# Column projections without the loop, without layer two's context queries, and with the rotary key taken from the rows product

**Trace summary.** How to read it: one execution, slowest core, us unless ns; L and a number is a source line. 1 busy time by engine, 2 the same in 40 slices (tenths; PEclk the granted TensorE clock), 3 DMA queues, 4 the chain that set the end, 5 groups by cost and what they waited for, 6 DMA issues and landing times. The chain is left out here.

```text
span 4052.0 us, 62489 instructions
## 1 busy us (share of the span) xinstructions
PE 3407.3 (84%) x25372; PEld 2684.7 (66%) x25372; DVE 1909.2 (47%) x2999; ACT 1101.2 (27%) x1926; POOL 1087.4 (27%) x1156
## 2 busy tenths in 40 slices
PE   5988889488978988997894989998679878888688
PEld 3875567366866777886782876666557756766567
DVE  5214542595265654213575214532882544554276
ACT  2002321474122111213412102321671312111251
POOL 2002101342024443223602012102440334442160
PEclk8988999699999999998997899999899989999899
DMA  5011001301012111435835011013102121211483
GB/s 231 3 48 51 7 28 67 89 27 58 25 61 72 55 50 41 129 121 175 287 114 222 15 50 62 8 38 110 47 22 70 47 75 59 59 59 61 152 281 128
DMA packets 200978, 334.38 MB, mean 83 GB/s; under 512 B 23424, under 2 KB 96896, under 8 KB 196992
## 3 DMA queue, kind: packets, MB, share of 16 engines
q1 hardware_dynamic: 171904, 283.34, 21.6%
q10 hardware_dynamic: 28800, 47.20, 3.1%
HBM read 249.45 MB, written 81.00 MB: 82 GB/s over the span
## 5 line engine op out<-in xcount | busy, mean ns | idle before, releaser
L89 PE MATMUL ps<-hh,wh_ds 128*128 128x512 f32 (+1 forms) x1600 | 669.5, 418 | 143.0 <-PEq L78 89.0
L91 PE MATMUL ps<-hh,wl_ds 128*128 128x512 f32 (+1 forms) x1600 | 613.2, 383 | 0.0
L90 PE MATMUL ps<-hl,wh_ds 128*128 128x512 f32 (+1 forms) x1600 | 612.4, 383 | 0.0
L89 PEld LDWEIGHTS ps<-hh,wh_ds 128*128 128x128 f32 x1600 | 317.5, 198 | 234.1 <-issue 118.4
L196 POOL CAST wh_ds<-raw_ds 128x512 fp32r<-128x512 f32 x160 | 103.7, 648 | 1154.4 <-POOLq L78 616.7
L90 PEld LDWEIGHTS ps<-hl,wh_ds 128*128 128x128 f32 x1600 | 318.4, 199 | 59.3 <-issue 13.1
L91 PEld LDWEIGHTS ps<-hh,wl_ds 128*128 128x128 f32 x1600 | 316.7, 198 | 56.7
L183 ACT ACTIVATE out_ds<-ps 128x512 f32<-128x512 f32 (+1 forms) x200 | 110.1, 550 | 539.6 <-PE ps L91 488.7
L1083 DVE TENSOR_REDUCE nmx_d<-ps 128x1 f32<-128x1280 f32 (+1 forms) x144 | 194.3, 1367 | 42.0 <-PE ps L1012 41.5
L198 POOL TENSOR_TENSOR wl_ds<-raw_ds,wh_ds 128x512 fp32r<-128x512 f32 x160 | 207.8, 1299 | 12.8
L1012 PE MATMUL ps<-kk_da,qs_da 128*128 128x512 f32 (+1 forms) x400 | 125.6, 424 | 91.4 <-ACT qk_da L1151 50.3
(11 more groups left out here) (320 smaller groups left out, 7463.5 us busy)
## 6 DMA issues: line engine op xcount, KB each, us to landing
gate_sums<-out_ds ACTq DMA_DIRECT2D x160, 256.0 KB, 2.0
raw_ds<-in_d_wmerge SPq DMA_DIRECT2D x128, 256.0 KB, 2.7
logit_mg<-gate_sums SPq DMA_DIRECT2D x128, 256.0 KB, 5.0
w_mr<-in_d_wmod SPq DMA_DIRECT2D x16, 1536.0 KB, 10.4
R_dr<-decay_rows SPq DMA_DIRECT2D x80, 256.0 KB, 4.3
qk_da<-turned_qk SPq DMA_DIRECT2D x32, 320.0 KB, 7.5
q_raw_da<-turned_qk SPq DMA_DIRECT2D x288, 32.0 KB, 1.8
acc_ou<-merged SPq DMA_DIRECT2D x18, 512.0 KB, 4.5
```

The lines of the kernel that those rows point to most:

```text
L89: pe.matmul(out, w_hi, x_hi, start=first, stop=False)
L90: pe.matmul(out, w_hi, x_lo, start=False, stop=False)
L91: return pe.matmul(out, w_lo, x_hi, start=False, stop=last)
```

**Starting point.**

- median of 3 runs: 4061.99 us (4055.02 to 4063.88)
- span of the profiled execution: 4052.0 us
- TensorE matmul busy: 3407.3 us (84%), 25372 instructions
- VectorE busy: 1909.2 us (47%)
- ScalarE busy: 1101.2 us (27%)
- GpSimd busy: 1087.4 us (27%)
- instruction queues q8 and q14: 274 packets, 3.84 MB

**Computes.**

```python
px_a, px_b, px_c, px_d, px_g = jnp.split(hx @ w_in[l], IN_SPLITS, -1)    # latent rows
pc_a, pc_b, pc_c, pc_d, pc_g = jnp.split(hc @ w_in[l], IN_SPLITS, -1)    # context rows
need_ctx = l < DEPTH - 1
...
cq, ckv, kr = jnp.split(p, [MLA_Q_LORA, MLA_Q_LORA + MLA_KV_LORA], -1)   # 256, 128, 32 columns
q = (rms_norm(cq, q_norm) @ w_uq).reshape(b, t, MLA_HEADS, MLA_NOPE + MLA_ROPE)
kv = (rms_norm(ckv, kv_norm) @ w_ukv).reshape(b, t, MLA_HEADS, MLA_NOPE + MLA_V)
...
yx = sweep_query_blocks(attend(k_all, v_all), qx)        # keys of all 1280 rows
yc = sweep_query_blocks(attend(kc, vc), qc) if need_ctx else None
...
oc_f, sc_f = run_direction(qc, kc, vc, gcx, bcx, s0, 0)  # DeltaNet: the context state is needed
ox_f, _ = run_direction(qx, kx, vx, gx, bx, sc_f, 0)
yc = finish(oc_f + oc_b) if need_ctx else None
```

**Patch.** The project stage takes a list of row chunks for each tile and is written out tile by tile for each engine, with six accumulators in turn, in place of the loop over pairs. In layer two the first two tiles of each branch (the queries) have the two latent chunks alone, and the stages behind them (normalisation, expansion, placing, scaling, convolution) skip the same context columns. Latent attention's fourth tile is gone: its 32 real columns are appended to the weights of the rows product, whose second part is now 304 columns wide, one VectorE copy for each row tile keeps them, and ten TensorE transposes in the expansion put them where the fourth tile was. Three small scratch tiles of the rotation lie in the latents' buffer instead of their own.

```diff
-T_MLA, T_DIFF, T_DN, T_GATE = 0, 4, 8, 14
-
-R_GMLP, R_DV, R_AB, R_COLS = 0, 512, 768, 784
+T_MLA, T_DIFF, T_DN, T_GATE = 0, 3, 7, 13
+
+R_GMLP, R_DV, R_AB, R_KR, R_COLS = 0, 512, 768, 784, 816
...
+def own_rows(l):
+
+    return 0 if l < DEPTH - 1 else CTX
+
+
+def own_chunks(l):
+
+    return [x for x in CHUNKS if x[0] >= own_rows(l)]
...
-def project(nc, m, l, first, tiles, out, chunks, name):
-
-
+def project(nc, m, l, first, spans, out, name):
+
+
+    tiles = len(spans)
...
-        n = len(chunks)
+        BANKS = 6
+        sums = [(j, c, at, width) for j in range(tiles) for c, (at, width) in enumerate(spans[j])]
+        until = [sum(x[0] <= j for x in sums) for j in range(tiles)]
...
-            per = [sum((s * n + c) % 2 == e for s in range(2) for c in range(n)) for e in range(2)]
-            order = [(s, c) for s in range(2) for c in range(n)]
-
-            def nth(s, c):
-
-                return sum((a * n + b) % 2 == (s * n + c) % 2 for a, b in order[:order.index((s, c))])
...
-                for s in range(2):
-                    sp.dma_start(w[:, s], m.d_win[l, first + s]).then_inc(w_in[s], 16)
-                fill.load(sp)
-                if tiles > 2:
-                    with sp.Fori(1, tiles // 2) as i:
-                        for s in range(2):
-                            sp.wait_ge(w_low, i * 2 + (s - 1))
-                            sp.dma_start(w[:, s], m.d_win[l, i * 2 + (first + s)]).then_inc(w_in[s], 16)
-
...
+                for j in range(tiles):
+                    if j == 2:
+                        fill.load(sp)
+                    if j >= 2:
+                        sp.wait_ge(w_low, j - 1)
+                    sp.dma_start(w[:, j % 2], m.d_win[l, first + j]).then_inc(w_in[j % 2], 16)
...
+                def cut(j):
+                    act.wait_ge(w_in[j % 2], 16 * (j // 2 + 1))
+                    if j >= 2:
+                        act.wait_ge(made, until[j - 2])
+                    act.activation(wh[:, j % 2], w[:, j % 2], ACT.Copy).then_inc(w_high, 1)
+
+                cut(0)
+                fill.move(act)
+                for n, (j, c, at, width) in enumerate(sums):
+                    if c == 1 and j + 1 < tiles:
+                        cut(j + 1)
+                    if n % 2 == 0:
+                        act.wait_ge(made, n + 1)
+                        act.activation(out[:, j, at:at + width], m.ps[:, n % BANKS, 0:width], ACT.Copy).then_inc(free_a, 1)
...
+                def cut(j):
+                    dve.wait_ge(w_high, j + 1)
+                    dve.tensor_tensor(wl[:, j % 2], w[:, j % 2], wh[:, j % 2].bitcast(F32), ALU.subtract).then_inc(w_low, 1)
+
+                cut(0)
+                for n, (j, c, at, width) in enumerate(sums):
+                    if c == 1 and j + 1 < tiles:
+                        cut(j + 1)
+                    if n % 2:
+                        dve.wait_ge(made, n + 1)
+                        dve.tensor_copy(out[:, j, at:at + width], m.ps[:, n % BANKS, 0:width]).then_inc(free_d, 1)
...
-                pe.sem_inc(made, 2 * n)
                 fill.tensor(pe)
-                with pe.Fori(0, tiles // 2) as i:
-                    for s in range(2):
-                        pe.wait_ge(w_low, i * 2 + (s + 1))
-                        for c, (at, width) in enumerate(chunks):
-                            e = (s * n + c) % 2
-                            pe.wait_ge(free_d if e else free_a, i * per[e] + (nth(s, c) + 1))
-                            for k in range(KD):
-                                mm = split_products(pe, m.ps[:, s * n + c, 0:width], wh[:, s, k], wl[:, s, k],
-                                                    m.hh[:, k, at:at + width], m.hl[:, k, at:at + width],
-                                                    k == 0, k == KD - 1)
-                            mm.then_inc(made, 1)
+                for n, (j, c, at, width) in enumerate(sums):
+                    if c == 0:
+                        pe.wait_ge(w_low, j + 1)
+                    if n >= BANKS:
+                        pe.wait_ge(free_d if n % 2 else free_a, (n - BANKS) // 2 + 1)
+                    for k in range(KD):
+                        mm = split_products(pe, m.ps[:, n % BANKS, 0:width], wh[:, j % 2, k], wl[:, j % 2, k],
+                                            m.hh[:, k, at:at + width], m.hl[:, k, at:at + width], k == 0, k == KD - 1)
+                    mm.then_inc(made, 1)
...
-                    dve.tensor_copy(m.ab[:, t], m.ps[:, 2 * (t % 2) + 1, BR:BR + 16]).then_inc(kept, 1)
+                    dve.tensor_copy(m.ab[:, t], m.ps[:, 2 * (t % 2) + 1, BR:BR + 16])
+                    dve.tensor_copy(m.kr[:, t], m.ps[:, 2 * (t % 2) + 1, BR + 16:BR + 16 + ROPE]).then_inc(kept, 1)
...
-        steps = [(grp, c) for grp in tiles for c in range(len(chunks))]
+        steps = [(grp, c) for grp in tiles for c in range(len(chunks)) if grp[0] not in short or chunks[c][0] >= own_rows(l)]
...
-        a = sb("a", [P, 512])
-        b = sb("b", [P, 2, 512])
-        perm = sb("perm", [P, P])
+        perm, a, b = spare[:, 0, 0:P], spare[:, 1, 0:512], spare[:, 2, 0:1024].rearrange("p (s c) -> p s c", s=2)
...
         jobs = []
         for at, width in CHUNKS:
+            jobs.append((width, None, [(raw[0:ROPE, 3, at:at + width], slice(0, ROPE))]))
+        for at, width in CHUNKS:
             cols = slice(at, at + width)
-            jobs.append((width, [(wq[:, j, 0:P], raw[:, j, cols]) for j in range(2)], [(qr[:, cols], slice(0, P))]))
+            if at >= own_rows(l):
+                jobs.append((width, [(wq[:, j, 0:P], raw[:, j, cols]) for j in range(2)], [(qr[:, cols], slice(0, P))]))
             for pair in range(HEADS // 2):
                 own = slice(2 * pair * NOPE, 2 * (pair + 1) * NOPE)
                 halves = [slice(a * NOPE, (a + 1) * NOPE) for a in range(2)]
-                jobs.append((width, [(wq[:, j, P:][:, own], raw[:, j, cols]) for j in range(2)],
-                             [(q[0:NOPE, 2 * pair + a, cols], halves[a]) for a in range(2)]))
+                if at >= own_rows(l):
+                    jobs.append((width, [(wq[:, j, P:][:, own], raw[:, j, cols]) for j in range(2)],
+                                 [(q[0:NOPE, 2 * pair + a, cols], halves[a]) for a in range(2)]))
                 jobs.append((width, [(wkv[:, own], raw[:, 2, cols])],
                              [(k[0:NOPE, 2 * pair + a, cols], halves[a]) for a in range(2)]))
...
-                    for a, (lhs, rhs) in enumerate(pairs):
+                    if pairs is None:
+                        at = CHUNKS[n][0]
+                        for b in range(width // P):
+                            mm = pe.transpose(m.ps[0:ROPE, n % 6, b * P:(b + 1) * P],
+                                              m.kr[:, at // P + b], m.ident)
+                    for a, (lhs, rhs) in enumerate(pairs or ()):
                         mm = pe.matmul(m.ps[:, n % 6, 0:width], lhs, rhs, start=a == 0, stop=a == len(pairs) - 1)
                     mm.then_inc(made, 1)
...
-                dve.tensor_copy(q[NOPE:QK, h], qr[h * ROPE:(h + 1) * ROPE, :])
+                dve.tensor_copy(q[NOPE:QK, h, own_rows(l):], qr[h * ROPE:(h + 1) * ROPE, own_rows(l):])
...
-        project(nc, m, l, T_MLA, 4, raw, CHUNKS, "pa")
+        project(nc, m, l, T_MLA, [own_chunks(l)] * 2 + [CHUNKS], raw, "pa")
         normalise_columns(nc, m, l, "na", raw, [[0, 1], [2]], m.ones, None, lambda g: P * len(g),
-                          lambda j: m.vec[:, V_QN + j:V_QN + j + 1], rate=6)
+                          lambda j: m.vec[:, V_QN + j:V_QN + j + 1], rate=6, short=(0,))
...
-            sp.dma_start(m.d_qk[:, 0:2], raw[0]).then_inc(q_out, 16)
+            sp.dma_start(m.d_qk[:, 0:2, own_rows(l):], raw[0][:, :, own_rows(l):]).then_inc(q_out, 16)
...
-                act.activation(qk[:, j], qk[:, j], ACT.Copy, scale=ROPE ** -0.5).then_inc(q_scaled, 1)
+                own = qk[:, j, own_rows(l):]
+                act.activation(own, own, ACT.Copy, scale=ROPE ** -0.5).then_inc(q_scaled, 1)
...
-        project(nc, m, l, T_DIFF, 4, qk, CHUNKS, "pd")
+        project(nc, m, l, T_DIFF, [own_chunks(l)] * 2 + [CHUNKS] * 2, qk, "pd")
...
+        def runs(j):
+            return [x for x in ((0, CTX), (CTX, ROWS)) if j >= 2 or x[0] >= own_rows(l)]
...
-                for n, (lo, hi) in enumerate(((0, CTX), (CTX, ROWS))):
+                for lo, hi in runs(j):
...
-                act.activation(acc[:, j % 2], qkv[:, j], ACT.Copy, scale=taps(j)[1]).then_inc(scaled, 1)
+                lo = runs(j)[0][0]
+                act.activation(acc[:, j % 2, lo:], qkv[:, j, lo:], ACT.Copy, scale=taps(j)[1]).then_inc(scaled, 1)
...
-        project(nc, m, l, T_DN, 6, qkv, CHUNKS, "pn")
+        project(nc, m, l, T_DN, [own_chunks(l)] * 2 + [CHUNKS] * 4, qkv, "pn")
         convolve(nc, m, l, qkv)
```

(38 more changed lines are left out.)

**Effect.** The kernel now needs 1.2% less time.

The changed kernel takes 4005.78 us (median of 4 runs, 4004.21 to 4007.59) against 4058.55 us of the kernel before on the same chip (4 runs, 4055.02 to 4063.88). The ratio is 0.9881, with a 95% interval from 0.9866 to 0.9896: 1.2% faster, some 42 to 54 us. In a second comparison on another occasion it took 4005.4 us (4 runs) against 4056.84 us (9 runs), a ratio of 0.9870 (0.9854 to 0.9887). The span of the profiled execution fell from 4052.0 to 4002.4 us, by 49.6 us.

What follows compares the result with a forecast made beforehand. TensorE was taken to set the pace where the change acts; 49 us removed less 12 us added gave 37 us, almost whole on the path, hence 4025 us, between 4012 and 4041.

Steps and rivals of the forecast that it cites:

- the loop cost nothing: In the projections: the loop costs TensorE nothing, steps across and within a pass both 8.32 us; writing it out gives nothing.
- The danger it named: Written-out code making engines wait for instructions: 2.8 us for each of 26 tiles, 73 us, about 4098 us; slower: chance 0.03.
- The fourth tile: Latent attention's projection, both layers: removing the fourth latent tile saves TensorE 2 x 13.8 = 27.6 us.
- the context sums: Layer two's projections: removing the 256-wide context sums of six query tiles saves 6 x 2.8 = 17 us.
- The wider rows product: Rows product: 32 more columns in 480 matmuls, 14 ns each, add 7 us.
- Twenty transposes: Added transposes at 0.2 to 0.27 us each, four having taken 1.09 us: 4 to 5 us added.
- the term for the shorter stages of layer two behind the projections: Layer two: shorter normalisation, convolution and placing may give 2 us more; the dense work they carried is only moved.
- 2.6 us for the expansion: Layer two's expansion: three query jobs of two matmuls removed, 1.7 us per 512-wide and about 0.9 per 256-wide job.
- TensorE sets the pace everywhere the change acts: Whole change: TensorE sets the pace where it acts, so the 37 us is on the path almost whole.
- the dense work that moved to it: Dense work carried by layer two's normalisation, convolution and placing: only moved, not saved; no separate size given.
- 27.6 + 17: Projections: 27.6 us for the fourth latent tile in both layers plus 17 us for layer two's six context sums.

**Why the prediction had the sign and the main mechanism right and was 12 to 16 us short.**

The main cause of the gain is that TensorE, which paces the projections, has fewer sums to make there. The six projection stages went from 508.4 to 459.1 us, 49.3 us of the 49.6 by which the profiled span fell. Putting the six context sums of layer two back made their three stages 16.6 us longer and the kernel 24 us slower; taking the rotary key from the rows product alone gained 24 us, leaving out the context queries alone 27 us, and the whole gained 51 to 53.

The prediction was a gain of 37 us, to 4025 us; 4005.8 us lies below its range, which ended at 4012. Point by point:

- That the loop cost nothing held: with the projections written out and nothing else changed, the six took 507.2 instead of 508.4 us, and the kernel 8 us more, not less. The danger it named, code that engines wait for at every tile (73 us), did not appear.
- The fourth tile at 13.8 us a layer and the context sums at 2.8 us each held in their stages: 14.1 us in layer one, 20.6 us in layer two, where tile and two sums give 19.4, and 16.6 us for the six sums put back, where 17 was said.
- The wider rows product was put at 7 us; the 32 columns lengthened a matmul by 13 ns, 6.2 us for 480. This held.
- Twenty transposes were put at 4 to 5 us, by a group of four that had taken 1.09 us; ten in a row took 1.09 us, so all took 2.2 us. Some 2 us too dear, mainly because the four had run at a granted clock of 0.50, 0.21 to 0.24 us from start to start, and the ten at 1.00, 0.11 us apart. The duration of the group also held the end of the last one, for which the next instruction does not wait.
- The step that failed most was the term for the shorter stages of layer two behind the projections: normalisation, convolution and placing "may give 2 us more", besides 2.6 us for the expansion. With these stages put back the kernel took 4016.1 instead of 4005.4 us, 10.7 us more and not 4.6. The expansion held (2.6 us at equal clock); the other term came to some 8 us instead of 2. The prediction took it that TensorE sets the pace everywhere the change acts. In the convolution it does not: VectorE works there without a break, and the stage lost 4.4 us with the same 120 matmuls. Only 1.6 us of this is the instructions left out. The rest goes with two subtractions of GpSimd that moved out of the stage; a VectorE instruction on 1023 columns takes 2.32 instead of 1.28 us beside one. That part is a matter of where the moved work happened to fall, for which the prediction had no term. Of what the normalisations lost (12.6 us), the gating stage took 11.1 us back with the dense work that moved to it, as the prediction had said.

With these two terms mended the sum is 37 + 6 + 2, or 45 us, at the edge of the second comparison's interval (46 to 59 us) and inside the first one's (42 to 54). The profiled spans differ by 49.6 us, and the missing 4 to 5 us are there what the projections lost above the forecast (49.3 us against 27.6 + 17). Half of that, 2.3 us, lies in layer one's differential attention and DeltaNet, where no work was removed; the first ran at a granted clock of 1.00 instead of 0.98. The median gains are another 2 to 3 us larger, and no run explains this. Nor do the single pieces settle it: the key alone gained 24 us (14 to 34) where its stages account for 20 (29.3 us less in the two latent projections, 8.6 us more in the rows product, 1.0 us more in the expansion), and putting the sums back cost 24 where they account for 16.6. The mean granted clock of whole runs accounts for some 2 us by an estimate from their averages, 0.927 before and 0.928 after.

In absolute time another 3 us of the miss is the start of the sum: 4061.99 us was the median of three runs, and with more runs the kernel before took 4058.6, 4053.9 and 4056.8 us.

**What to carry to other kernels.**

Cost a removed matmul by the spacing of the evictions around it, not by recorded durations, which hold the end of a pipeline. Cost an added one by a row that ran at the granted clock of the place where it will stand: the same kind of transpose started every 0.21 us at 0.50 and every 0.11 us at 1.00. When work is left out at the head of a chain, go through every stage behind it and ask which engine paces that one: here the stage that VectorE paced kept its whole shortening, while the stages that carried moved work paid nearly all of it again elsewhere. Look also at what moves on the other engines: two GpSimd subtractions less beside VectorE went with 2.7 us. A hardware loop around these long sums cost TensorE nothing that could be seen.

**What the runs showed of the hardware.**

- An fp32 transpose of 128 rows has a recorded duration of 0.27 us at a granted clock of 1.00 and of 0.42 us at 0.50; in a row they start every 0.11 us at 1.00 (ten of 32 columns in 1.09 us, forty of 128 columns in 4.56 us) and every 0.21 us at 0.50. The Trainium skill, page "TensorE: Matmul & The Clock Gate", section "Part 4: PE-mode transpose", has about 275 ns for a 128x128 one, in bf16, within a kernel; the trace has about that as a duration at 1.00 (273 ns), and not as a price.
- A 512-wide matmul with a weight load of its own costs 229 ns in the projections (5.5 us for 24) and a 256-wide one 118 ns (2.82 us for 24), at a granted clock of 0.96 to 1.00. The same page of the Trainium skill, section "Back-to-back issue gap", has a gap of N/2.4 + 2.5 ns for an isolated matmul at the higher clock, so 216 and 109 ns, and beside it a sustained 131 ns for 512 columns; the measured spacing is near the first and far from the second, and the measurement decides.
- VectorE's fp32 instruction on 1023 columns with two tensor operands took 1.28 us, and 2.32 us where 1.24 us of a GpSimd subtraction (1.36 us) fell into it, five times out of five in layer two's convolution before.
- One kernel's runs differ by more than was allowed for: the kernel before took from 4044.2 to 4066.5 us in 14 runs of one comparison, and the written-out one from 4053.2 to 4070.5 in 10, while the changed kernel stayed within 4001.8 and 4009.4 in 8 runs. The mean granted clock goes with part of it (some 2 us for 0.001 in the longer series); what makes one kernel steadier than another the runs do not show.
